# Landing the weight stream of a transformer layer by 4 MB transfers in three buffers instead of 2 MB transfers in six, with the query groups moved between the key groups

## The chip, the cores and the metric

The kernel runs on the 8 cores of one Trainium2 chip. A time is the device time of the slowest core in microseconds (us). All eight cores run the same program; each reads its own full copy of the weights and does the rows of its own 64 tokens.

## What is computed

One transformer layer, float32 throughout, sequence 512, model width 2048, batch 1. Cut to what matters:

```
mod = silu(c) @ w_ada + b_ada                      # 6 parts of 2048
h   = rms_norm(x, norm1_w) * (1 + scale1) + shift1
q_a, k_a, v_a, q_f, k_f, v_f, f_logit, g_a, g_f = split(h @ w_in)
y_a = sliding_window_attention(rope(norm(q_a)), rope(norm(k_a)), v_a, sinks) @ w_o_swa
y_f = forgetting_attention(norm(q_f), norm(k_f), v_f, log_sigmoid(f_logit + b)) @ w_o_fox
x   = x + gate1 * ((sigmoid(g_a) * y_a + sigmoid(g_f) * y_f) @ w_out)
h2  = rms_norm(x, norm2_w) * (1 + scale2) + shift2
g, u = split(h2 @ w_ffn_in)                        # 5632 each
out = x + gate2 * ((silu(g) * u) @ w_ffn_out)
```

Each core needs the keys and values of "forgetting attention" (FoX) for all 512 tokens, and everything else for its own 64 tokens only (128 for the window's keys).

## The kernel before

**The stream.** All large weights are cut into units of 1 MiB: 128 partitions x 2048 floats, four blocks of 512 columns. There are 328 units: 96 of `w_ada` ("ada units", a0 to a95) and 232 others ("w units", w0 to w231). `UNITS` fixes their order. Two neighbours lie together in memory, 16384 B per partition, and land by one 2 MiB transfer (`pair<-stream`) issued by SP (line 347). Six pair buffers form a ring of 12 MiB. SP walks the pairs in order; before it issues pair m it waits until both units of pair m-6 have been used (lines 331 to 338: `ada_used` from PE, `ada_mac` from VectorE, `unit_done` from PE). From the pair that holds the first unit of group `yf3` on there are two more buffers, which lie where FoX keys were; SP waits once for the end of FoX for these (`p_out`, line 328).

**The first stretch.** Ada units a0 to a31 are multiplied on PE (line 446, 8 matmul records each), and give the halves of scale1 and shift1. `turn_half` (line 454) turns a finished half, VectorE adds the bias (line 919), ScalarE then applies it to eight of the sixteen blocks of `hid` (line 735, `h_ready`): blocks 0 to 7 need a0 to a15, blocks 8 to 15 need a16 to a31. SP also lands x (4 MiB, in four) and two small tables, behind pairs 0 to 2 in its queue. The order of the stream is a0 to a15, w0, w1, a16 to a31, then w2.

**Key and value groups.** Units w0 to w15 are the four groups kv0 to kv3. A kv unit (line 469) is 32 matmul records against all 512 tokens. PE works in program order: a0 to a15, w0, w1, eight blocks of the forget gate (`gates`, line 463), a16 to a31, and then w2, w3, and so on. kv unit q of a group needs blocks of `hid` up to 4(q+1). From w3 on each kv unit has four ada units ahead of it in the stream; VectorE multiplies and sums these (line 909, two instructions each), GpSimd adds two halves (line 379), PE sums over partitions in the middle of a kv unit (line 432). ScalarE copies finished groups out of PSUM, squares them for the norm, and copies turned keys.

**After the keys.** w16 to w19 (`kva`) are the keys and values of the window. Then come "row groups" of four units, qa0, qa1, qf0, qf1 (queries), gate0 to gate7, with 8 matmul records a unit (line 574) for the core's 64 tokens; then the output projections ya and yf, wo, the 22 groups of the first feed-forward matrix and fo0 to fo3. A finished row group is copied out by ScalarE (`evict`, line 793) and turned by PE (`flip`, line 586) two units later. Attention lies at fixed units among the gate groups: window scores at `SWA_S`, four FoX steps at `FOX_S`, seven units apart; FoX products are line 696, scores lines 677 to 679. A flip result is used at a further delay (`USE_V`, `USE_S`).

**The end.** The last pair lands as one unit and then four blocks of 256 KiB with a semaphore each, so that PE can start on each block of the last unit as it lands.

Of the kernel before, what the change touches and what calls it, by code (L numbers as in the profile page):

```python
# [7 lines left out]
P = 128  # L8
# [8 lines left out]
S = 512  # L17
# [25 lines left out]
PITCH = 2 * UNIT + 256  # L43
# [14 lines left out]
GROUPS = ([(f"kv{g}", UK) for g in range(4)] + [("kva", UK)] + [(n, UK) for n in ("qa0", "qa1", "qf0", "qf1")]  # L58
# [6 lines left out]
for _name, _n in GROUPS:  # L65
# [4 lines left out]
KV_UNITS = 4 * UK  # L70
ROWS = [n for n, _ in GROUPS[5:]]
# [7 lines left out]
UNITS = ([("a", a) for a in range(2 * ADA_STEPS)] + [("w", w) for w in range(EARLY)]  # L79
         + [("a", a) for a in range(2 * ADA_STEPS, A_HEAD)])  # L80
# [31 lines left out]
def lag(name, steps):  # L112
    if name in (f"wo{OG - 1}", f"fo{OG - 1}"):
# [14 lines left out]
KVA_E, QA_E, QF_E = LAST["kva"], LAST["qa1"], LAST["qf1"]  # L128

SWA_S = QF_E + 4  # L130
FOX_S = [QF_E + n for n in (10, 17, 24, 31)]
# [4 lines left out]
ATT_AT = KVA_E + 14  # L136

KEYS_AT = {UK * (g + 1) + 1 + t: (UK * g + 2 * t, UK * g + 2 * t + 1) for g in range(2) for t in range(2)}

assert len(UNITS) % 2 == 0  # L140
PAIRS_N = len(UNITS) // 2
PAIR_SLOT, PAIR_BEFORE, PAIR_USES = ring(PAIRS_N, RAW_RING // 2, MORE_RAW // 2, AT["w", FIRST["yf3"]] // 2)
RAW_SLOT = [2 * PAIR_SLOT[n // 2] + n % 2 for n in range(len(UNITS))]
# [16 lines left out]
def build(nc, x_t, cols_in, wf_in, stream_in, core_in, att_in, out):  # L160
    with ExitStack() as ctx:
# [17 lines left out]
        pair = [next_at(f"pair{i}", 2 * UNIT) for i in range(RAW_RING // 2)]  # L179
# [9 lines left out]
        def param(name, i=0, n=None):  # L189
# [24 lines left out]
        st_of = at("st_of", ST + 4 * KD * OWN + 4 * HQ * OWN, HQ * OWN)  # L214
        st_h2 = at("st_h2", ST + 4 * KD * OWN, KD * OWN)
# [13 lines left out]
        pair += [at(f"pair{RAW_RING // 2 + i}", KF + 8 * i * UNIT, 2 * UNIT) for i in range(MORE_RAW // 2)]  # L229
        raw = [t[:, e * UNIT:(e + 1) * UNIT] for t in pair for e in range(2)]  # L230
# [12 lines left out]
        q_raw, q_sq = ([next_at(f"{n}{i}", S) for i in range(2)] for n in ("q_raw", "q_sq"))  # L243
# [29 lines left out]
        raw_landed = [sem(f"raw_landed{i}") for i in range((RAW_RING + MORE_RAW) // 2)]  # L273
# [16 lines left out]
        q_copied, q_summed, q_rooted, q_inverted, q_spread, q_scaled, qa_ready, qf_ready = (  # L290
            sem(n) for n in ("q_copied", "q_summed", "q_rooted", "q_inverted", "q_spread", "q_scaled", "qa_ready", "qf_ready"))
# [31 lines left out]
        def _(sp):  # L323
            sp.dma_start(cols[:], cols_in).then_inc(cols_landed, 16)
            for m in range(PAIRS_N):
                if PAIR_BEFORE[m] is None and m >= RAW_RING // 2:

                    sp.wait_ge(p_out, PAIRS)
                elif m >= RAW_RING // 2:

                    for used, j in UNITS[2 * PAIR_BEFORE[m]:2 * PAIR_BEFORE[m] + 2]:
# [6 lines left out]
                slot = PAIR_SLOT[m]  # L338
                if m == PAIRS_N - 1:

                    sp.dma_start(raw[2 * slot], stream_in[m, :, 0:UNIT]
                                 ).then_inc(raw_landed[slot], 16)
                    for j in range(UK):
                        sp.dma_start(cut(raw[2 * slot + 1], j, UN), stream_in[m, :, UNIT + j * UN:UNIT + (j + 1) * UN]
                                     ).then_inc(last_landed[j], 16)
                else:
                    sp.dma_start(pair[slot][:], stream_in[m, :, 0:2 * UNIT]).then_inc(raw_landed[slot], 16)
                if m in (0, 1):
# [71 lines left out]
        def _(pe):  # L420
            mm = nc.tensor.matmul

            def landed(n):
                pe.wait_ge(raw_landed[RAW_SLOT[n] // 2], 16 * PAIR_USES[n // 2])
# [47 lines left out]
            def kv_unit(w):  # L472

                g, q = divmod(w, UK)
# [28 lines left out]
            for w in range(EARLY):  # L503
                kv_unit(w)
            pe.wait_ge(wf_ready, 1)
            pe.wait_ge(x_rooted, 1)
            gates(range(HB))
            for a in range(2 * ADA_STEPS, A_HEAD):
                ada(a)
                if a == 3 * ADA_STEPS + 1:  # L510
                    turn_half(2)
            turn_half(3)

            def turn_keys(h):
# [8 lines left out]

            for w in range(EARLY, KV_UNITS):
                kv_unit(w)
                if w == UK - 1:
                    gates(range(HB, KD)).then_inc(f_done, 1)
                if w == UK:

                    pe.wait_ge(f_copied, 1)  # L530
                    for t in range(TB):
                        last = mm(bank[F_BANK][:, t * HQ:(t + 1) * HQ], lhsT=cut(f_rows, t, P), rhs=f_pick, start=True,
                                  stop=True)
                    last.then_inc(f_turned, 1)
                for hh in KEYS_AT.get(w, ()):
                    turn_keys(hh)

            def row_unit(w):
# [29 lines left out]
                for j in range(UK):  # L568
# [4 lines left out]
                    o = bank[r % 2][k % 2 * OWN:(k % 2 + 1) * OWN, :]  # L573
# [3 lines left out]
            def flip(name):  # L577
# [3 lines left out]
                if r >= 2:  # L581
                    pe.wait_ge(flip_used[r % 2], r // 2)
                if r == 1:
                    pe.wait_ge(ka_scaled, 1)
                for j in range(UK):
                    last = mm(bank[FLIP_BANK[r % 2]][:, j * OWN:(j + 1) * OWN], lhsT=cut(rows[r % 2], j, P), rhs=dup,  # L586
# [8 lines left out]
            for w in range(KV_UNITS, NW):  # L595
                if w <= KVA_E:
                    for i in SUMS_AT.get(w, ()):
                        sum_half(i)
                    landed(AT["w", w])
                    if w == FIRST["kva"]:  # L600

                        pe.wait_ge(z_ready, 1)
                    for j in range(UK):
# [22 lines left out]
                for job, e in enumerate((QA_E, QF_E)):  # L626
                    if w == e + 5:

                        for used in flip_used:
                            pe.wait_ge(used, job + 1)  # L630
# [8 lines left out]
                    if w == e + 7:  # L639
# [72 lines left out]
        def _(act):  # L712
# [25 lines left out]
            def copy_sums(g):  # L738
# [465 lines left out]
```

## Time and profile before

| | us |
|---|---|
| median of 3 runs | 1064.66 |
| lowest and highest | 1061.33, 1065.16 |
| the profiled execution, its time | 1062.65 |
| the same, span of its slowest core (core 5) | 1060.8 |
| spans of the eight cores | 1051.6 to 1060.8 |
| PE busy in core 5 | 858.1 (81%) |
| VectorE busy | 212.9 (20%) |
| bytes moved by DMA in core 5 | 350.22 MB |

The time of an execution is a little over its longest span. Busy PE time is an upper view of PE's work, because matmuls overlap. The DMA share is the mean busy share of the core's 16 DMA engines; the rate beside it is what they moved. PE's clock is given as a share of 2.4 GHz: 0.50 is 1.2 GHz.

### The profile page before, as it was taken

To read this page: it belongs to the slowest core of one execution; us is meant where nothing else is said; L and a number is where in the kernel's file an instruction comes from. 1 tells how busy PE (TensorE), PEld (TensorE's weight loads), DVE (VectorE), ACT (ScalarE), POOL (GpSimd) and SP (SyncE) were. 2 spreads that over 40 slices of the span, in tenths; PEclk is the share of its full clock that TensorE was granted. 3 is DMA by queue.
4 is the path that set the end of the run, shared out by engine and by line. 5 is a ranking of instruction groups with operands and counts; after the bars stand their busy time and mean duration, and the time that the engine had idled before them with its cause. 6 is when DMAs were issued, how large, how long until landed. Compare 5 with 4: busy or idle time off the path is not lost.

```text
span 1060.8 us, 9294 instructions; the slowest of 8 cores (1051.6 to 1060.8 us)
## 1 busy us (share of the span) xinstructions
PE 858.1 (81%) x3362; PEld 363.4 (34%) x3362; DVE 212.9 (20%) x279; ACT 120.1 (11%) x261; POOL 30.5 (3%) x28
## 2 busy tenths in 40 slices
PE   3768879999999849788988877877767777877778
PEld 0223234544544313343434333333223223322222
DVE  0220036766656650110000102000000000000000
ACT  1302022113100001021112100100000000000000
POOL 0000000000000001010000000000000000000000
PEclk9858969999999969999999988989989999888877
DMA  9999699999999999999999999999999999999995
GB/s 279 331 334 332 203 339 340 331 338 338 342 342 338 340 342 336 340 340 341 338 343 340 341 339 338 338 337 342 334 340 340 342 339 341 342 343 337 338 342 185
DMA packets 25962, 350.22 MB, mean 330 GB/s; under 512 B 2880, under 2 KB 3776, under 8 KB 4416
## 3 DMA queue, kind: packets, MB, share of 16 engines
q1 hardware_dynamic: 25920, 349.64, 97.3%
q8 instruction: 29, 0.48, 0.2%
q14 instruction: 13, 0.11, 0.0%
HBM read 349.10 MB, written 0.52 MB: 330 GB/s over the span
## 4 chain that ended last, share of the span: by engine, by line
DMA 65%; PE 32%; issue 1%; ACT 1%; DVE 0%; SPq 0%; ACTq 0%; DVEq 0%
DMA pair<-stream 65%; PE bank L469 19%; PE bank L574 8%; PE bank L446 1%; PE bank L432 1%; PE bank L586 1%; PE bank L696 1%; PE bank L497 0%; ACT hid L735 0%; PE bank L463 0%; PE bank L454 0%; PE bank L521 0%; PE bank L677 0%; PE bank L678 0%; PE bank L679 0%
## 5 line engine op out<-in xcount | busy, mean ns | idle before, releaser
L574 PE MATMUL bank<-pair,st_h 128*64 128x512 f32 x1088 | 275.4, 649 | 84.1 <-DMA pair<-stream 80.9
L469 PE MATMUL bank<-pair,hid 128*128 128x512 f32 x544 | 248.5, 616 | 28.7 <-DMA pair<-stream 21.7
L574 PEld LDWEIGHTS bank<-pair,st_h 128*64 128x64 f32 x1088 | 88.9, 147 | 236.0 <-issue 235.0
L469 PEld LDWEIGHTS bank<-pair,hid 128*128 128x128 f32 x544 | 105.8, 198 | 159.6 <-issue 159.6
L909 DVE SCALAR_TENSOR_TENSOR acc<-pair,cact,acc 128x1024 f32<-128x1024 f32 x112 | 137.5, 1286 | 76.1 <-DMA pair<-stream 76.1
L574 PE MATMUL bank<-pair,st_u 128*64 128x512 f32 x352 | 99.0, 716 | 27.7 <-DMA pair<-stream 27.7
L793 ACT ACTIVATE rows<-bank 128x512 f32<-128x512 f32 x50 | 29.9, 598 | 418.1 <-PE bank L574 418.1
L446 PE MATMUL bank<-pair,cact 128*32 128x512 f32 x256 | 43.5, 817 | 39.2 <-DMA pair<-stream 39.2
L586 PEld LDWEIGHTS bank<-core,rows 128*128 128x128 f32 x400 | 50.2, 197 | 44.7 <-issue 44.7
L574 PEld LDWEIGHTS bank<-pair,st_u 128*64 128x64 f32 x352 | 31.4, 160 | 90.7 <-issue 90.5
L586 PE MATMUL bank<-core,rows 128*128 128x64 f32 x400 | 57.1, 287 | 2.0 <-ACT rows L793 2.0
L1085 DVE TENSOR_TENSOR st_u<-bank,silu_g 128x256 f32<-128x256 f32 x11 | 4.7, 425 | 266.6 <-PE bank L586 266.6
L574 PE MATMUL bank<-pair,st_m 128*64 128x512 f32 x128 | 32.4, 644 | 10.4 <-DMA pair<-stream 10.4
L446 PEld LDWEIGHTS bank<-pair,cact 128*32 128x32 f32 x256 | 9.0, 129 | 66.4 <-issue 66.4
L1094 DVE SCALAR_TENSOR_TENSOR result<-bank,mod,x 128x64 f32<-128x64 f32 x16 | 3.4, 278 | 125.9 <-PE bank L586 125.9
L379 POOL TENSOR_TENSOR acc<-acc,acc 128x1024 f32<-128x1024 f32 x8 | 18.7, 2343 | 224.7 <-DVE acc L909 224.7
L574 PE MATMUL bank<-pair,st_of 128*64 128x512 f32 x64 | 16.3, 656 | 3.9 <-DMA pair<-stream 3.9
L574 PEld LDWEIGHTS bank<-pair,st_m 128*64 128x64 f32 x128 | 9.9, 144 | 26.6 <-issue 26.4
L906 DVE TENSOR_SCALAR acc<-pair,cact 128x1024 f32<-128x1024 f32 x16 | 16.8, 1092 | 8.6 <-DMA pair<-stream 8.2
L497 PE MATMUL bank<-sq,ones 128*128 128x512 f32 x32 | 17.0, 658 | 0.7 <-ACT sq L721 0.6
L919 DVE TENSOR_TENSOR mod<-bank,cols 128x8 f32<-128x8 f32 x4 | 0.7, 165 | 83.4 <-PE bank L454 83.4
L432 PEld LDWEIGHTS bank<-ones,acc 128*128 128x128 f32 x128 | 15.6, 192 | 4.1 <-issue 4.1
(146 smaller groups left out, 299.5 us busy)
## 6 DMA issues: line engine op xcount, KB each, us to landing
pair<-stream SPq DMA_DIRECT2D x163, 2048.0 KB, 34.7
hid<-x_t SPq DMA_DIRECT2D x4, 1024.0 KB, 20.8
pair<-stream SPq DMA_DIRECT2D x1, 1024.0 KB, 38.5
pair<-stream SPq DMA_DIRECT2D x4, 256.0 KB, 38.8
att<-att SPq DMA_DIRECT2D x1, 576.0 KB, 29.5
out<-result SPq DMA_DIRECT2D x4, 128.0 KB, 22.2
core<-core SPq DMA_DIRECT2D x1, 231.0 KB, 34.9
cols<-cols SPq DMA_DIRECT2D x1, 80.0 KB, 2.5
```

What stands on the lines that cost most here:

```text
L379: g.tensor_tensor(even[:], even[:], odd[:], ALU.add).then_inc(ada_added, 1)
L432: last = mm(o, lhsT=cut(acc[i % 2][0], b, P), rhs=ones[:, 0:1], start=True, stop=True)
L446: last = mm(o, lhsT=cact[:, AK * step + e, None].to_broadcast([P, 32]), rhs=cut(raw[RAW_SLOT[n]], at_, UN), start=step == 0, stop=step == ...
L469: return mm(o, lhsT=cut(hid, k)[:, toks], rhs=cut(raw[RAW_SLOT[AT["w", w]]], j, UN), start=k == 0, stop=k == KD - 1)
L497: mm(bank[X_BANK][:], lhsT=all_ones, rhs=sq[k % 2][:], start=k == 0, stop=k == KD - 1).then_inc(x_summed, 1)
L574: last = mm(o, lhsT=cut(st, k, OWN), rhs=cut(raw[slot], j, UN), start=k < 2, stop=k >= n * UK - 2)
L586: last = mm(bank[FLIP_BANK[r % 2]][:, j * OWN:(j + 1) * OWN], lhsT=cut(rows[r % 2], j, P), rhs=dup, start=True, stop=True)
L696: last = mm(bank[O_BANK][:, h * OWN:(h + 1) * OWN], lhsT=vf[:, v0:v0 + DH], rhs=prob_t[i % 2][:, t * P + hh * OWN:t * P + (hh + 1) * OWN], ...
L793: do(rows[r % 2][:], bank[r % 2][:], ACT.Copy).then_inc(evicted, 1)
L906: v.tensor_scalar(dst, src, c, None, ALU.mult).then_inc(ada_mac, 1)
L909: v.scalar_tensor_tensor(out=dst, in0=src, scalar=c, in1=dst, op0=ALU.mult, op1=ALU.add).then_inc(ada_mac, 1)
L1085: v.tensor_tensor(cut(st_u, g, UK * OWN), f, silu_g[:], ALU.mult).then_inc(u_ready, 1)
```

## The change

Four neighbours lie together (`TOGETHER = 4`), 32768 B per partition, and land by one 4 MiB transfer into one of three buffers (plus one from `yf3` on). SP issues set m when all four units of set m-3 have been used. The bytes, their number and the ring's 12 MiB stay. The groups' order is now kv0, qa0, kv1, qa1, kv2, qf0, kv3, qf1, kva, so the w numbers shift: w0 to w3 kv0, w4 to w7 qa0, w8 to w11 kv1, and so on; kva is w32 to w35. From kv1 on, five ada units stand ahead of each kv unit and none among row groups or kva. w0 stands ahead of a20 and w1 ahead of a28, in the stream and in PE's program. The sets of the first stretch are thus:

```
set 0..4: a0..a19       set 5: w0 a20 a21 a22    set 6: a23 a24 a25 a26   set 7: a27 w1 a28 a29
set 8: a30 a31 w2 a32   set 9: a33 a34 a35 w3    set 10: w4 w5 w6 w7      set 11: a36..a39
set 12: a40 w8 a41 a42  set 13: a43 a44 a45 w9   set 14: a46..a49         set 15: a50 w10 a51 a52 ...
```

The query rows are copied out of bank 4 into space of the later `st_oa`/`st_of` and squared after kva; FoX steps stand four units apart, ending at the same unit as before. ScalarE issues the transfer of the attention tables (`att`) instead of SP. The last set lands as three units in one transfer and then the four 256 KiB blocks. The diff, cut:

```
-PITCH = 2 * UNIT + 256
+TOGETHER = 4
+PITCH = TOGETHER * UNIT + 256
-GROUPS = ([(f"kv{g}", UK) for g in range(4)] + [("kva", UK)] + [(n, UK) for n in ("qa0", "qa1", "qf0", "qf1")]
+Q_GROUPS = ("qa0", "qa1", "qf0", "qf1")
+GROUPS = ([(n, UK) for g in range(4) for n in (f"kv{g}", Q_GROUPS[g])] + [("kva", UK)]
...
-EARLY = 2
-SHARES = [0] * (EARLY + 1) + [4] * (KV_UNITS - EARLY - 1) + [4, 4, 4, 0]
+EARLY_AT = (2 * ADA_STEPS + 4, A_HEAD - 4)
+SHARES = [0 if w <= EARLY or not IS_KV[w] else 4 if w < LAST["kv0"] + 2 else 5 for w in range(KVA_E + 1)]
...
+Q_JOB = (KVA_E + 5, KVA_E + 9)
-SWA_S = QF_E + 4
-FOX_S = [QF_E + n for n in (10, 17, 24, 31)]
+SWA_S = KVA_E + 13
+FOX_S = [SWA_S + n for n in (6, 10, 14, 18)]
...
@@ SP
-            for m in range(PAIRS_N):
-                if PAIR_BEFORE[m] is None and m >= RAW_RING // 2:
+            for m in range(SETS):
+                if SET_BEFORE[m] is None and m >= RAW_RING // TOGETHER:
                     sp.wait_ge(p_out, PAIRS)
...
-                    for used, j in UNITS[2 * PAIR_BEFORE[m]:2 * PAIR_BEFORE[m] + 2]:
+                    for used, j in UNITS[TOGETHER * SET_BEFORE[m]:TOGETHER * (SET_BEFORE[m] + 1)]:
...
-                    sp.dma_start(raw[2 * slot], stream_in[m, :, 0:UNIT]
-                                 ).then_inc(raw_landed[slot], 16)
+                    body = (TOGETHER - 1) * UNIT
+                    sp.dma_start(sets[slot][:, 0:body], stream_in[m, :, 0:body]).then_inc(raw_landed[slot], 16)
...
-                    sp.dma_start(pair[slot][:], stream_in[m, :, 0:2 * UNIT]).then_inc(raw_landed[slot], 16)
+                    sp.dma_start(sets[slot][:], stream_in[m, :, 0:TOGETHER * UNIT]).then_inc(raw_landed[slot], 16)
...
-                if m == AT["w", ATT_AT] // 2:
-                    sp.wait_ge(unit_done, KVA_E + 1)
-                    sp.dma_start(att[:], att_in).then_inc(att_landed, 16)
@@ PE
-            for w in range(EARLY):
-                kv_unit(w)
-            pe.wait_ge(wf_ready, 1)
-            pe.wait_ge(x_rooted, 1)
-            gates(range(HB))
             for a in range(2 * ADA_STEPS, A_HEAD):
+                for w in range(EARLY):
+                    if a == EARLY_AT[w]:
+                        kv_unit(w)
+                if a == EARLY_AT[-1]:
+                    pe.wait_ge(wf_ready, 1)
+                    pe.wait_ge(x_rooted, 1)
+                    gates(range(HB))
                 ada(a)
@@ ScalarE
+            def keep_q(r):
+                job, half = divmod(r, 2)
+                act.wait_ge(flip_done, r + 1)
+                do(cut(q_raw[job], half, UK * OWN), bank[4][:, 0:UK * OWN], ACT.Copy).then_inc(flip_used[r % 2], 1)
...
+                    act.dma_start(att[:], att_in).then_inc(att_landed, 16)
```

## Rows read from the trace of the kernel before

**Rows 1.** Page, part 2: rate in 40 slices of 26.5 us

```profile
GB/s 279 331 334 332 203 339 340 331 338 338 342 342 338 340 342 336 340 340 341 338 343 340 341 339 338 338 337 342 334 340 340 342 339 341 342 343 337 338 342 185
```

**Rows 2.** Page, part 4: chain of work that ended last, by engine

```profile
DMA 65%; PE 32%; issue 1%; ACT 1%; DVE 0%; SPq 0%; ACTq 0%; DVEq 0%
```

**Rows 3.** Windows of core 5; last three columns: PE clock, DMA share, GB/s

```profile
100.00:166.30 66.30, 54.72 (x230) 21.43 (x229) 14.13 (x15) 6.96 (x10) 1.04 (x1) 0.82 0.86 284
0.00:166.30 166.30, 117.63 (x439) 42.50 (x440) 27.84 (x37) 28.33 (x41) 2.12 (x9) 0.81 0.93 305
110.00:115.00 5.00, 5.00 (x27) 1.63 (x29) 0.00 (x0) 0.00 (x0) 0.00 (x0) 1.00 0.00 0
116.00:130.00 14.00, 10.24 (x96) 3.39 (x88) 0.34 (x2) 0.60 (x1) 0.00 (x0) 0.96 1.01 294
400.00:1040.00 640.00, 512.92 (x2255) 213.22 (x2256) 35.07 (x101) 59.40 (x124) 9.62 (x11) 0.91 1.00 340
```

**Rows 4.** Waits of the DMA queue of SP: total, times, longest

```profile
SPq L337 <- PE bank L469: 257.4, 20, 22.8
SPq L328 <- PE bank L696: 12.1, 1, 12.1
```

**Rows 5.** Timeline of PE, core 5: start, us, instruction, idle before

```profile
72.72 3.64 PE L446 MATMUL bank<-pair,cact 128*32 128x512 f32 x16 [3.17 <-DMA pair<-stream]
82.57 30.40 PE L469 MATMUL bank<-pair,hid 128*128 128x512 f32 x64 [3.50 <-ACT hid L735]
112.90 1.92 PE L463 MATMUL bank<-hid,st_f 128*32 128x512 f32 x16
114.64 8.77 PE L446 MATMUL bank<-pair,cact 128*32 128x512 f32 x80
137.04 3.64 PE L446 MATMUL bank<-pair,cact 128*32 128x512 f32 x16 [2.03 <-DMA pair<-stream]
141.59 1.84 PE L454 MATMUL bank<-core,ada_rows 128*128 128x2 f32 x8 [0.91 <-ACT ada_rows L730]
146.94 30.64 PE L469 MATMUL bank<-pair,hid 128*128 128x512 f32 x64 [3.51 <-ACT hid L735]
249.19 20.85 PE L469 MATMUL bank<-pair,hid 128*128 128x512 f32 x48
```

**Rows 6.** Page, part 6: the stream's transfers, issue to landing

```profile
pair<-stream SPq DMA_DIRECT2D x163, 2048.0 KB, 34.7
```

**Rows 7.** Windows of core 1, beside others that had run dry

```profile
112.00:118.00 6.00, 6.00 (x60) 1.82 (x56) 0.00 (x0) 0.00 (x0) 0.00 (x0) 1.00 1.05 418
```

**Rows 8.** Windows of core 5, while x_t was landing and after

```profile
20.00:45.00 25.00, 18.32 (x57) 5.11 (x56) 0.00 (x0) 9.40 (x14) 0.29 (x1) 0.86 0.99 331
45.00:70.00 25.00, 14.54 (x72) 3.87 (x72) 13.32 (x19) 1.34 (x3) 0.00 (x0) 0.68 1.00 335
```

**Rows 9.** Timeline of PE, later: a sum, rows, flip, FoX

```profile
217.36 1.84 PE L432 MATMUL bank<-ones,acc 128*128 128x1 f32 x16
527.78 3.65 PE L574 MATMUL bank<-pair,st_h 128*64 128x512 f32 x16
531.37 1.10 PE L586 MATMUL bank<-core,rows 128*128 128x64 f32 x8
550.55 1.02 PE L678 MATMUL bank<-kf,qf 128*128 128x512 f32 x2
563.23 0.61 PE L592 MATMUL bank<-core,prob 128*128 128x128 f32 x4
568.31 1.95 PE L696 MATMUL bank<-prob_t,vf 128*128 128x64 f32 x16
```

**Rows 10.** Timeline of PE at the end

```profile
1046.71 8.63 PE L574 MATMUL bank<-pair,st_u 128*64 128x512 f32 x32 [1.07 <-DMA pair<-stream]
```

**Rows 11.** Windows of core 5 at the end

```profile
1050.00:1052.00 2.00, 2.00 (x11) 0.68 (x9) 0.00 (x0) 0.00 (x0) 0.00 (x0) 0.81 0.19 69
```

**Rows 12.** Page, part 5: VectorE's half steps of the ada units

```profile
L909 DVE SCALAR_TENSOR_TENSOR acc<-pair,cact,acc 128x1024 f32<-128x1024 f32 x112 | 137.5, 1286 | 76.1 <-DMA pair<-stream 76.1
```

More of the change, by code:

```diff
@@ L112, in lag @@
 def lag(name, steps):
+    if name in Q_GROUPS:
+        return -1
     if name in (f"wo{OG - 1}", f"fo{OG - 1}"):
@@ L177, in next_at @@
             return t
-        pair = [next_at(f"pair{i}", 2 * UNIT) for i in range(RAW_RING // 2)]
+        sets = [next_at(f"set{i}", TOGETHER * UNIT) for i in range(RAW_RING // TOGETHER)]
         ones = next_at("ones", 1)
@@ L228, in build @@
         k_rows = [at(f"k_rows{b}", VF + (TB + b) * T, UN) for b in range(TB)]
-        pair += [at(f"pair{RAW_RING // 2 + i}", KF + 8 * i * UNIT, 2 * UNIT) for i in range(MORE_RAW // 2)]
-        raw = [t[:, e * UNIT:(e + 1) * UNIT] for t in pair for e in range(2)]
+        sets += [at(f"set{RAW_RING // TOGETHER + i}", KF + 4 * TOGETHER * i * UNIT, TOGETHER * UNIT) for i in range(MORE_RAW // TOGETHER)]
+        raw = [t[:, e * UNIT:(e + 1) * UNIT] for t in sets for e in range(TOGETHER)]
         ACC = VF + HQ * T
@@ L593, in turn @@
                 last.then_inc(sem_, n)
[L595 to L598, printed above, removed]
+            for w in range(EARLY, NW):
+                if w <= KVA_E and IS_KV[w]:
+                    kv_unit(w)
+                    if w == LAST["kv0"]:
+                        gates(range(HB, KD)).then_inc(f_done, 1)
+                    if w == FIRST["kv1"]:
+                        pe.wait_ge(f_copied, 1)
+                        for t in range(TB):
+                            last = mm(bank[F_BANK][:, t * HQ:(t + 1) * HQ], lhsT=cut(f_rows, t, P), rhs=f_pick,
+                                      start=True, stop=True)
+                        last.then_inc(f_turned, 1)
+                    for hh in KEYS_AT.get(w, ()):
+                        turn_keys(hh)
+                elif FIRST["kva"] <= w <= KVA_E:
                     landed(AT["w", w])
@@ L608, in _ @@
                     row_unit(w)
+                for r in range(4):
+                    if w == FLIP_Q[r]:
+                        flip(Q_GROUPS[r])
                 for name in ending(w, FLIP):
@@ L625, in _ @@
                     last.then_inc(logs_turned, 1)
[L626 to L630, printed above, removed]
+                for job, e in enumerate(Q_JOB):
+                    if w == e:
+                        pe.wait_ge(q_squared, job + 1)
                         if job == 0:
@@ L812, in _ @@
                     do(kass[:], kass[:], ACT.Sqrt, bias=eps[:], scale=1.0 / DH).then_inc(ka_rooted, 1)
+                    for job in range(2):
+                        for used in flip_used:
+                            act.wait_ge(used, job + 1)
+                        do(q_sq[job][:], q_raw[job][:], ACT.Square).then_inc(q_squared, 1)
                 if w == KVA_E + 6:
@@ L940, in _ @@
                 modulation(i)
-            for w in range(EARLY, KV_UNITS):
+            for w in range(EARLY, KVA_E + 1):
                 for a in range(BEFORE[w], BEFORE[w + 1]):
@@ L967, in _ @@
                                         ).then_inc(k_normed, 1)
-            for w in range(KV_UNITS, NW):
-                if w <= KVA_E:
-                    for a in range(BEFORE[w], BEFORE[w + 1]):
-                        ada(a)
+            for w in range(KVA_E + 1, NW):
                 for i in MOD_AT.get(w, ()):
@@ L1145, in units, with together @@
     return w.reshape(k // (UK * P), UK, P, n // UN, UN).transpose(3, 0, 2, 1, 4).reshape(n // UN, k // (UK * P), P, UNIT)
[L1148 to L1150 removed]
+def together(stream, ada):
+    out = np.zeros((SETS, P, PITCH), np.float32)
     for n, (kind, i) in enumerate(UNITS):
[L1152 removed]
+        out[n // TOGETHER, :, n % TOGETHER * UNIT:(n % TOGETHER + 1) * UNIT] = (ada if kind == "a" else stream)[i]
     return out
@@ L1185 @@
     wf = w_in[:, FL0:G0].reshape(KD, P, HQ).transpose(1, 0, 2).reshape(P, KD * HQ)
-    shared = {"cols": np.ascontiguousarray(params), "wf": np.ascontiguousarray(wf), "stream": paired(stream, ada)}
+    shared = {"cols": np.ascontiguousarray(params), "wf": np.ascontiguousarray(wf), "stream": together(stream, ada)}
     maps = []
```

189 lines of the change are left out of this document (95 added, 94 removed).

## The prediction

> **What bounds the kernel now.** The strip of DMA rates comes first [rows 1]: 336 to 344 GB/s in nearly every slice, with three holes: the first slice (279), the fifth (203, from 106 us on) and the last (185). The chain of waits agrees: 65% of the span is DMA [rows 2]. The windows put numbers on it: 340 GB/s at a DMA share of 1.00 from 400 to 1040 us, but 284 GB/s from 100 to 166.3 us, with zero bytes from 110 to 115 us and 294 GB/s from 116 to 130 us [rows 3]. So the kernel is the stream's bytes at 340 GB/s plus the holes, and a change is worth what it does to the rate, to the holes and to the work after the last byte. The second hole costs 66.3 x (1 - 284/340) = 10.9 us. The SP queue's waits name its cause: one wait of 22.8 us for the kv units of line 469 [rows 4], and PE's timeline shows w0 and w1 running from 82.57 to 112.97 us [rows 5]; the seventh pair from there needs their buffer. Elsewhere PE is behind in places, but the DMA share stays 1.00, so that costs nothing.
>
> **The change part by part.**
>
> *Rate.* A unit is 1.049 MB, 3.1 us at 340 GB/s. Halving the number of transfers could save a fixed cost of each. But a 2 MiB transfer takes 34.7 us from issue to landing [rows 6] and 6.2 us of the stream, so five others are queued behind it, and the share of 1.00 leaves no gap to close. Core 1 reached 418 GB/s with the same 16 KiB rows from 112 to 118 us [rows 7], when other cores had run dry: rows of 16 KiB can go a quarter faster than 340, so what holds them at 340 is shared between the cores, which longer rows don't relieve. The window in which the 8 KiB rows of x land (20 to 45 us) has 331 GB/s, the next 335 [rows 8]: 1.2% at most for rows half as long. I take 0; the ends are the slices' own spread of about 1% each way, 10 us either side.
>
> The Trainium skill, DMA: Bandwidth & Descriptors, section "Bandwidth", speaks for the change: it has one transfer of 1 MB at 341 GB/s and one of 16 MB at 425, and its section "Anatomy of one DMA — SWDGE (gpsimd) path" fits 2.0 us plus bytes over 436 GB/s. By that fit, an estimate, one transfer of 4.19 MB takes 11.6 us where two of 2.10 MB take 13.6. Taken whole, that is 15% of the stream, some 900 us in all; with the trace's share of 1.00 and 34.7 us of queue it gets a chance of 0.01, inside B's.
>
> *The first sets.* x's second half now lies behind 8 MiB of stream, not 4, so it lands some 12.5 us later and VectorE has normalized `hid` some 10 us later, near 70 us. It is needed only when a0 to a15 are done, which is at 80, since set 3 is used whole from 72.7: hidden under the ada units; without that cover it would cost those 10. SP's releases for sets 3 to 7 come at some 31, 57, 66, 80 and 92 us, with one or two sets still queued each time: nothing.
>
> *The hole moves.* I follow PE. Set 3 is the byte of the old pair 7, whose units PE starts at 72.72 us [rows 5]. Set 5 (w0) is 8 units later: 72.7 + 8 x 3.1 = 97.5; I take 97. The old w0 and w1 together took 30.40 us from an idle PE; warm, 48 records take 20.85, so a warm unit is 13.9 us and a start from idle adds 2.6 [rows 5]. Ada units warm are 8.77/10 = 0.9 us, the gate blocks 1.9, a turn 1.84 at the half clock granted there (0.50, the 1.2 GHz level) and some 1.0 at 2.4 GHz. From a31's end (137.04 + 3.64) to w2's start (146.94) were 6.3 us (copy, turn, bias, four blocks on ScalarE) [rows 5]; with the turn at full clock I take 5.3. Then:
> w0 97 to 113.5; a20 to a22 to 116.2; a23 to a26 with a turn to 120.9; set 7 is there at 97 + 25 = 122; a27, w1 to 136.8; gates, a28, a29 to 140.5; a30, a31 to 142.3; w2 starts 147.6 after an idle stretch and ends 147.6 + 13.9 + 2.8 = 164.3.
> The ring: set 8 goes out when set 5 is used (116.2), set 9 at 120.9, set 10 at 140.5, set 11 only when w2 is done: 164.3. From release to first bytes were 2.2 us before (112.97 to about 115.2, with nothing moved up to 115 [rows 3]), so set 11 flows from 166.5. Sets 0 to 10 with x and the tables are 48.4 MiB = 50.7 MB. The kernel before has moved 305 x 166.3 = 50.7 MB at 166.3 us [rows 3]. At 100 us 50.7 - 66.3 x 0.284 = 31.9 MB have been moved, so unhindered the bytes of set 10 end at 100 + 18.8/0.337 = 156, so a hole of about 10 us opens at 156 in place of the one at 106: nothing is gained, 0.2 us is lost. Ends: w2 4 us earlier or later, so -4 to +4.
>
> *The slow restart.* After its hole the old kernel moved 294 GB/s for 14 us [rows 3], 1.9 us below 340. At 166.3 it has paid this; the new one has it still ahead: +1.9 (0 to 4). Set 12 waits for w3, 164.3 + 13.9 = 178.2, bytes from 180.4; set 11 at 294 GB/s lasts 166.5 + 14.3 = 180.8 and hides that wait. With a fast restart it would cost 1.6.
>
> *Query groups between keys, shares of five.* In the stretch of a kv group the stream now takes 28 units, 86.8 us, PE 4 x 13.9 + 4 x 1.83 (half of the 3.65 of two row units [rows 9]) + sums of 1.84 and turns, some 73 us: PE fits. The ring is what is tight. Taking the landing of the set of w8 as t, w8 with a sum ends t+15.7, w9 and a turn t+30.7; bytes queued reach t+37 less 3 to 4 us, and 2.2 go to the restart. (The 3 to 4: when pair 7 has landed, 72.7 us, that is 20.4 MiB = 21.4 MB; but 31.9 - 27.3 x 0.336 = 22.7 MB had been moved, so the mean of the 16 engines is 1.3 MB, 3.9 us, ahead of the slowest.) That leaves a margin of about 0.7. VectorE's ten half steps at 1.29 us [rows 12] are 12.9 of 18.5 us, and each set of four ada units alone 10.3. I take 0; 0 to 3 us for three such groups, more in a rival. ScalarE's and VectorE's moved steps (copies, squares, `q_rms`) lie beside the stream; ScalarE's issue of `att` stands before two copies which wait for nothing late. SP loses an `att` issue and half the stream's issues, all beside its own waits: nothing.
>
> *FoX four units apart.* Per set of four units PE has 2 x 3.65 row units, a flip 1.1, three score products of 1.02, a turn of 0.6 and products of 1.95 [rows 9]: 14.0 against 12.4 of stream, a lag of 1.6 for each of two sets. The single wait of SP for `p_out` (12.1 us before [rows 4], harmless, since the three pairs of w76 to w81, 18.6 us, were queued) now stands in front of set 44, with one set, 12.4 us, queued. `p_out` follows the landing of set 42 by 3.65 + 1.1 + 1.95 + a lag of about 2 = 8.7; bytes flow 2.2 later, at 10.9. That is before 12.4 but after the mean engine runs out: 0.5 (0 to 3).
>
> *The end.* Before, pair 162 landed at 1046.71 and PE ran four units without a wait in 8.63 us [rows 10], although the last bytes came till about 1052 [rows 11]. Now PE can't begin before three of the last four units are there, one unit later: +3.1, and the same four units follow; the idle stretch ahead of them is 4 us, not 1.07, for which I add 0.2: +3.3 (1 to 6). What comes after (copy, flip, the last output) is unchanged.
>
> Sum: 0 + 0.2 + 1.9 + 0 + 0.5 + 3.3 = 5.9, say 6.3 with 0.4 for set 12. That is on the profiled execution's 1062.65, 1068.95. The median of the runs is 2.0 higher than the profiled one, so I forecast 1064.66 + 6.3 = 1071.
>
> **The rivals.** A change of under 0.5%, 5.3 us, can't be told from none: 1059.3 to 1070.0 is "same".
> A, the forecast: the hole only moves and the end is longer; 1068 to 1075. Chance 0.41.
> B, the rate: long rows run 1% better between shared neighbours, as the slices of 343 GB/s show to be possible. -10.3 + 6.3: 1060.7. For it: nobody has shown what the shared limit is. Against: [rows 7, 8]. Chance 0.18.
> C, the hole closes: set 5 lands earlier, or w2's inputs are ready sooner, so that PE stays ahead of the ring. Then 10.9 us come back: 1064.7 - 10.9 + 3.8 = 1057.6. For it: w0 and w1 no longer run back to back, and no wait of SP for both at once is left. Against: PE's own chain from 97 to 164.3 has 5 us of idleness only. Chance 0.12.
> D, no change: the restart runs at full rate and the body lands early enough that the end costs 1: 0.2 + 0.5 + 1.0 = 1.7, 1066.4. For it: a core that restarts early runs fast, as core 1 did [rows 7]. Against: core 5, the slowest, got 294 GB/s [rows 3]. Chance 0.17.
> E, much slower: three buffers are too few where two kv sets follow each other. Place: SP's wait for the set of w9 (and w11, w17, w19, w25, w27); it decides once PE needs over 37 - 3.5 - 2.2 = 31.3 us for both, 0.6 more than I have. At 2 us each for six sets that is 12 us less the 4 of A's uncertain terms: about 1079. Chance 0.12.
>
> **How the numbers follow.** Faster by over 0.5% takes most of C, and the better part of B: 0.18. Same: the rest of B, D and the low edge of A: 0.37. Slower: most of A and E: 0.45. The range reaches from C's 1058 to E's 1079; A's own is 1068 to 1075.
>
> **What would show it.** The strip of rates: slice 5 at 335 or more and slices 6 and 7 low (156 to 181 us). SP's longest wait for line 469, ending near 164 us, with w2 ending there. The rate from 400 to 1040 us: 340, or 343 for B. SP's `p_out` wait with a window under 300 GB/s near 560 to 590 us or none. At the end, a landing of the body with four units unbroken behind it, 3 us more after the last bytes but four. Holes of 2 us each between 200 and 400 us would be E. Rows of 343 GB/s over the whole steady stretch, or no hole at 156 us, would make the forecast wrong.

## The result, and the profile after

The changed kernel takes 1068.13 us (median of 18 executions), the kernel before 1064.25 us beside it (18 executions). The ratio is 1.0039, 95% interval 1.0024 to 1.0055: slower by 4.2 us, 2.6 to 5.9. The forecast was 1071, slower by 6.3. Some executions of every kernel here take some per cent longer (up to 1124 us) while the cores of one die are granted a lower clock; the ratios, and every median and range in the experiments below, leave them out. In the two profiled executions the spans of the eight cores went from 1051.6 to 1060.8 us before to 1061.4 to 1066.4: the slowest core lost 5.6 us, the mean core 7.9.

The page of the profile after (strip of 40 slices of 26.7 us, then packets), and the chain:

```profile
GB/s 287 327 333 339 334 285 207 319 340 332 331 336 338 339 339 329 335 341 344 340 340 331 330 337 336 344 342 342 342 340 345 341 344 341 345 340 342 342 342 193
DMA packets 14153, 350.21 MB, mean 328 GB/s; under 512 B 1568, under 2 KB 2464, under 8 KB 3104
...
DMA 56%; PE 40%; issue 1%; ACT 1%; DVE 1%; SPq 0%; ACTq 0%; DVEq 0%
```

The fifth slice, 203 in [rows 1], is whole now (334); the sixth to eighth (285, 207, 319) have the hole, 133 to 213 us. It moved later and grew. The chain of waits has 56% DMA and 40% PE instead of 65% and 32% [rows 2]: PE's steps stand on the chain for longer. Slices from the 26th on stand at 340 to 345 where the old strip had 334 to 343. Windows of core 0, the slowest; the last three columns are PE's clock, DMA share and GB/s:

```profile
0.00:166.30 166.30, 107.60 (x431) 39.32 (x432) 23.57 (x33) 28.14 (x41) 2.50 (x9) 0.86 0.93 305
...
160.00:165.00 5.00, 5.00 (x13) 2.18 (x12) 0.00 (x0) 0.00 (x0) 0.00 (x0) 1.00 0.01 3
165.00:170.00 5.00, 5.00 (x13) 2.28 (x12) 0.00 (x0) 0.00 (x0) 0.00 (x0) 1.00 0.30 105
...
180.00:185.00 5.00, 5.00 (x30) 1.33 (x30) 2.04 (x2) 2.68 (x10) 0.00 (x0) 1.00 0.71 275
...
200.00:400.00 200.00, 172.88 (x525) 83.01 (x524) 117.12 (x111) 21.93 (x58) 12.85 (x5) 0.91 1.00 336
400.00:640.00 240.00, 218.85 (x947) 98.64 (x947) 46.04 (x75) 35.49 (x77) 14.66 (x13) 0.96 0.99 336
640.00:1040.00 400.00, 305.97 (x1287) 117.13 (x1285) 13.57 (x43) 23.07 (x43) 0.00 (x0) 0.88 1.00 342
```

Up to 166.3 us the new kernel has moved just what the old one had (305 GB/s in both, [rows 3]), but it has its restart ahead. From 200 to 640 us it runs at 336 against 340, and after 640 at 342. The loss up to 400 us shows as single windows in which the core's DMA engines are partly idle, in core 3 for instance:

```profile
260.00:265.00 5.00, 5.00 (x14) 1.94 (x12) 0.00 (x0) 0.60 (x1) 0.00 (x0) 1.00 0.86 297
265.00:270.00 5.00, 5.00 (x25) 1.74 (x26) 2.35 (x3) 3.99 (x18) 0.00 (x0) 1.00 0.82 229
```

PE's timeline of core 0 shows the chain that sets the hole (start, us, instruction, idle before):

```profile
96.21 16.17 PE L478 MATMUL bank<-set,hid 128*128 128x512 f32 x32 [7.30 <-DMA set<-stream]
...
124.02 15.94 PE L478 MATMUL bank<-set,hid 128*128 128x512 f32 x32
...
150.69 29.97 PE L478 MATMUL bank<-set,hid 128*128 128x512 f32 x64 [3.50 <-ACT hid L764]
```

These are w0, w1, and w2 with w3. The waits of SP's DMA queue (total, times, longest) answer to [rows 4]:

```profile
SPq L350 <- PE bank L478: 260.8, 20, 23.0
...
SPq L341 <- PE bank L725: 18.1, 1, 18.1
```

The mean over the eight cores, worked out from the same windows of both kernels, makes an account; the last column is (difference) x (stretch) / 340:

| stretch, us | before GB/s | after GB/s | cost, us |
|---|---|---|---|
| 0 to 100 | 317.8 | 321.4 | -1.1 |
| 100 to 150 | 289.0 | 335.4 | -6.8 |
| 150 to 200 | 338.5 | 254.8 | +12.3 |
| 200 to 400 | 340.0 | 335.5 | +2.7 |
| 400 to 480 | 339.2 | 334.4 | +1.1 |
| 480 to 640 | 340.1 | 337.9 | +1.0 |
| 640 to 1030 | 339.8 | 342.0 | -2.5 |

That is 6.7 us, of the mean core's 7.9; the rest is the end. It is an account of one execution of each kernel.

### The profile page after: what moved, and what is told of

It is laid out like the page before. It is cut to its first block, busy times and chain, and to the rows that moved or that the text cites. A ratio compares the mean times of both kernels' runs of the same rounds, so it can differ in the third digit from the quotient of the medians.

```text
span 1066.4 us, 9263 instructions; the slowest of 8 cores (1061.4 to 1066.4 us)
## 1 busy us (share of the span) xinstructions
PE 849.8 (80%) x3362; PEld 355.7 (33%) x3362; DVE 213.4 (20%) x279; ACT 119.3 (11%) x259; POOL 32.3 (3%) x28
## 4 chain that ended last, share of the span: by engine, by line
DMA 56%; PE 40%; issue 1%; ACT 1%; DVE 1%; SPq 0%; ACTq 0%; DVEq 0%
DMA set<-stream 53%; PE bank L478 17%; PE bank L581 15%; DMA hid<-x_t 3%; PE bank L600 2%; PE bank L455 1%; PE bank L441 1%; PE bank L506 1%; PE bank L725 1%; PE bank L706 0%; PE bank L708 0%; PE bank L707 0%; PE bank L606 0%; ACT hid L764 0%; PE bank L736 0%
## 5 line engine op out<-in xcount | busy, mean ns | idle before, releaser
L581 PE MATMUL bank<-set,st_h 128*64 128x512 f32 x1088 | 272.9, 647 | 68.8 <-DMA set<-stream 66.2
L478 PE MATMUL bank<-set,hid 128*128 128x512 f32 x544 | 259.1, 636 | 50.1 <-DMA set<-stream 46.6
L478 PEld LDWEIGHTS bank<-set,hid 128*128 128x128 f32 x544 | 109.0, 205 | 188.4 <-issue 188.4
L581 PEld LDWEIGHTS bank<-set,st_h 128*64 128x64 f32 x1088 | 82.9, 147 | 226.1 <-issue 223.8
L944 DVE SCALAR_TENSOR_TENSOR acc<-set,cact,acc 128x1024 f32<-128x1024 f32 x112 | 136.8, 1286 | 88.4 <-DMA set<-stream 88.4
L581 PE MATMUL bank<-set,st_u 128*64 128x512 f32 x352 | 92.9, 686 | 30.2 <-DMA set<-stream 30.2
L455 PE MATMUL bank<-set,cact 128*32 128x512 f32 x256 | 37.2, 717 | 36.1 <-DMA set<-stream 36.1
L581 PEld LDWEIGHTS bank<-set,st_u 128*64 128x64 f32 x352 | 30.6, 157 | 88.6 <-issue 88.3
L581 PE MATMUL bank<-set,st_m 128*64 128x512 f32 x128 | 33.5, 664 | 9.0 <-DMA set<-stream 8.8
L941 DVE TENSOR_SCALAR acc<-set,cact 128x1024 f32<-128x1024 f32 x16 | 19.7, 1272 | 18.4 <-DMA set<-stream 18.1
```

Source lines behind the costliest of these rows:

```text
L455: last = mm(o, lhsT=cact[:, AK * step + e, None].to_broadcast([P, 32]), rhs=cut(raw[RAW_SLOT[n]], at_, UN), start=step == 0, stop=step == ...
L478: return mm(o, lhsT=cut(hid, k)[:, toks], rhs=cut(raw[RAW_SLOT[AT["w", w]]], j, UN), start=k == 0, stop=k == KD - 1)
L581: last = mm(o, lhsT=cut(st, k, OWN), rhs=cut(raw[slot], j, UN), start=k < 2, stop=k >= n * UK - 2)
L941: v.tensor_scalar(dst, src, c, None, ALU.mult).then_inc(ada_mac, 1)
L944: v.scalar_tensor_tensor(out=dst, in0=src, scalar=c, in1=dst, op0=ALU.mult, op1=ALU.add).then_inc(ada_mac, 1)
```

## The experiments

My theory after the comparison: (1) the coarse ring costs, because a 4 MiB buffer comes free only with its fourth unit: the hole, 100 to 200 us, and the dents to 640; (2) something about the large transfers gives 0.7% of rate in the steady part; (3) the end costs 1 to 3 us. The rivals: the new order of groups is what costs; and the higher rate is only a matter of timing. Four kernels went first, on chip 6, beside a single execution of the kernel before (1065.8 us), so I take no ratio there. Three of them ran again on chip 8, beside 20 executions of the kernel before (1050.3 to 1054.9 us, median 1052.8). The last four ran on chip 3, again beside a single one (1072.0 us). The chips differ: the kernel before takes 1064 us in the result above and 1053 on chip 8, so times and rates are set side by side within one chip only, or by the ratio.

**Pairs in the new order.**

```
-TOGETHER = 4
+TOGETHER = 2
```

> The changed kernel with two units per transfer again (16384 B per partition, six buffers of 2 MiB), everything else as changed: the new order of groups, w0 and w1 apart. Theory (coarse sets cost, longer rows give a little back): the hole after w2 shrinks, because a pair is released by two units and not four; 100 to 200 us comes back to some 305 to 315 GB/s, 200 to 400 us to 340, the window 560 to 600 us to 340, 640 to 1040 us falls from 342 to 340, and the end is 3 us shorter: 1062 to 1065 us. Rival (the new order itself costs, not the sets): 1067 to 1069 us with the same rates in 100 to 400 us as the changed kernel.

Measured: median 1068.2 us (1060.4 to 1072.8, four executions), which is the rival's time. Its rates don't decide it: 326 GB/s from 100 to 200 us, clearly over the changed kernel's 295, but 336 from 200 to 400 at granted clocks of 0.84 to 0.86. Again, on chip 8:

> The changed kernel with pairs again, new order kept; the first series of it ran at a low granted clock. Theory (the coarse release costs 4 to 6 us between 100 and 640 us and the late start of the last units 3; long rows give 3 back after 640 us): 1060 to 1064 us, 0.995 to 1.000 of the kernel before, with 338 to 340 GB/s from 200 to 640 us. Rival (the new order costs): 1066 to 1069 us.

Measured: 1047.6 us, the kernel before 1052.8 beside it: ratio 0.9957 (0.9941 to 0.9973), inside the 0.995 to 1.000 expected; the time in us was set for another chip. This kernel differs from the kernel before by all of the change but the grain: the order of groups, w0 and w1 apart, the moved steps of the query rows, the FoX steps nearer together, `att` issued by ScalarE. So these together are faster by 0.4%, the opposite of the first rival; which of them gives it wasn't timed. The mean core has 336 GB/s from 100 to 200 us, 342 from 200 to 400, 341 from 400 to 640 and 342 after it: hardly a hole, and no dents.

**w0 and w1 earlier.** The hole is PE's chain from w0 on, and w0 waits for set 5:

```
-EARLY_AT = (2 * ADA_STEPS + 4, A_HEAD - 4)
+EARLY_AT = (2 * ADA_STEPS, 3 * ADA_STEPS)
```

> The changed kernel with w0 ahead of a16 and w1 ahead of a24 instead of a20 and a28. Theory (the hole from 155 to 168 us is PE's own chain from w0 to w2, and w0 starts at 96 us only because set 5 lands then): w0 starts near 84 us in set 4, PE has a26 to a31 done as they land, w2 starts near 141 us instead of 150.7 and set 11 goes out near 155 instead of 166; the hole loses 8 us and the time is 1059 to 1062 us. Rival (the hole hangs on when blocks 8 to 15 of hid are ready, or the restart costs the same wherever it is): w2 starts after 147 us, time 1065 to 1068 us.

Measured: 1080.6 us (1078.8 to 1090.2, four executions), above both expectations, and 12 above pairs in the same series. Its trace has 312 to 324 GB/s from 200 to 400 us in the cores, with granted clocks of 0.83 and 0.84, where pairs in the same series had 332 to 339 at 0.84 to 0.86. So a ring of three starves when PE is slow, and a ring of six much less. Again:

> Four units together, w0 ahead of a16 and w1 ahead of a24. In the first series cores at a high clock started w2 at 140.5 us, at a low clock the key stretch starved. Theory: 7 to 9 us below the changed kernel, 1059 to 1062 us, ratio to the kernel before 0.995 to 0.999. Rival (what the hole gives back is lost again where the eight cores run closer to PE's pace between 180 and 400 us): 1065 to 1068 us, with under 330 GB/s from 200 to 400 us at a granted clock over 0.9.

Measured: 1057.8 us, ratio 1.0070 (1.0038 to 1.0102). The theory's ratio of 0.995 to 0.999 is missed: the time is 10 us below the changed kernel's, but the kernel before is 11 us faster on that chip too, and the ratio is no better than the changed kernel's 1.0039 (the intervals overlap). The mean rate in 200 to 400 us was 338 GB/s, not under 330, so the rival's mark is missing too; pairs have 342 there on the same chip. What the traces have is a smaller hole: the mean core moved 64.3 MB from 0 to 200 us, against 61.6 in the changed kernel, 7.8 us of stream. As the changed kernel wasn't run on that chip, what part of this is the edit's and what the chip's stays open.

**The end in smaller pieces.**

```
-sp.dma_start(sets[slot][:, 0:body], stream_in[m, :, 0:body]).then_inc(raw_landed[slot], 16)
+sp.dma_start(sets[slot][:, 0:two], stream_in[m, :, 0:two]).then_inc(raw_landed[slot], 16)
+sp.dma_start(sets[slot][:, two:body], stream_in[m, :, two:body]).then_inc(third_landed, 16)
```

> The changed kernel with the last set's first three units landing as two and one, each with its own semaphore, then the four blocks as before. Theory (PE's last four units begin one unit later in the changed kernel): they begin about 3 us before the body would be whole; PE's end stands 2 to 3 us nearer to the last bytes, 1065 to 1066 us. Rival (the last bytes themselves bound the end): under 1 us is gained, 1067 to 1068 us.

Measured: 1079.2 and 1087.3 us in two executions, above both expectations; nothing more can be read from them. With the early w0 and w1, on chip 6 and then on chip 8:

> Both edits, w0 ahead of a16 and w1 ahead of a24, and the last set's body in two transfers. If the two costs lie in different places they add: 8 + 2.5 us off the changed kernel, 1057 to 1060 us, 4 to 7 us below the kernel before. If the chip gives back elsewhere what a shorter hole saves (a rate that falls when eight cores run without pause), it ends no lower than the better of the two alone.

> The same and the last set's body in two transfers: 1 to 3 us below the kernel with the early w0 and w1 alone, 1056 to 1060 us, if the end is bound by PE's last units; within 0.5 us of it if the last bytes bound it.

Measured: 1087.8 us (1081.5 to 1090.6, four executions) in the first, a miss of the 1057 to 1060. Its profiled execution shows, within itself, what PE's clock does to this ring. Cores 3 and 5, 200 to 400 us:

```profile
200.00:400.00 200.00, 168.57 (x508) 80.22 (x507) 123.03 (x115) 22.00 (x58) 15.57 (x6) 0.92 1.00 338
200.00:400.00 200.00, 181.74 (x467) 84.48 (x466) 105.86 (x101) 21.56 (x57) 12.85 (x5) 0.77 0.91 303
```

At a granted clock of 0.92 the DMA share is 1.00; at 0.77 it is 0.91, so the ring of three had at times nothing left to land into. On chip 8 the kernel took 1056.1 us, ratio 1.0031 (1.0021 to 1.0042): by the medians 1.7 us below the early w0 and w1 alone, inside the expected 1 to 3, by the ratios 4, whose intervals touch. So the gain is likely and its size open. PE's timeline of it, core 0, the slowest:

```profile
82.71 17.00 PE L480 MATMUL bank<-set,hid 128*128 128x512 f32 x32 [4.50 <-DMA set<-stream]
...
142.22 29.99 PE L480 MATMUL bank<-set,hid 128*128 128x512 f32 x64 [3.50 <-ACT hid L768]
...
1033.24 15.65 PE L585 MATMUL bank<-set,st_u 128*64 128x512 f32 x64 [2.31 <-DMA set<-stream]
```

w2 starts at 142.2 instead of 150.7, as the theory said (near 141). In the third line the last eight units run without a wait, 15.65 us from the landing of the last set but one, so in this core the end hangs on PE's own work and not on the pieces of the last set.

**Pairs with the early w0 and w1**, the first two edits together:

> Pairs, with w0 ahead of a16 and w1 ahead of a24, in the new order. Theory (a pair ring frees its buffers earlier, so there is little hole left to close in it): 0 to 3 us below the same with pairs alone, 1057 to 1062 us. If long rows are what matters in the steady part, this is 2 to 3 us slower there than four units together, 340 against 342 GB/s from 640 to 1040 us, and the best kernel is the one with four together and both repairs; if the ring's grain matters more, this one is the best.

Measured: 1046.7 us, ratio 0.9940 (0.9927 to 0.9953), 1.0 us below pairs alone, as expected. Windows of its slowest core, 5, and then of core 0 of the four-unit kernel with both edits, same chip, same series:

```profile
640.00:1000.00 360.00, 264.50 (x1139) 103.38 (x1140) 9.71 (x28) 20.16 (x37) 0.00 (x0) 0.92 1.00 342
400.00:640.00 240.00, 221.10 (x998) 99.91 (x996) 31.89 (x76) 37.86 (x82) 11.95 (x12) 0.95 1.00 341
100.00:200.00 100.00, 90.80 (x352) 38.95 (x345) 34.67 (x34) 17.43 (x50) 3.38 (x2) 0.95 1.00 341
200.00:400.00 200.00, 170.71 (x514) 81.20 (x513) 123.38 (x113) 21.55 (x57) 14.82 (x6) 0.94 1.00 343
```

```profile
155.00:160.00 5.00, 5.00 (x13) 2.17 (x12) 0.00 (x0) 0.00 (x0) 0.00 (x0) 1.00 0.10 43
...
640.00:1000.00 360.00, 275.08 (x1174) 106.57 (x1176) 12.29 (x38) 21.68 (x41) 0.00 (x0) 0.90 1.00 344
400.00:640.00 240.00, 221.15 (x970) 99.35 (x970) 38.26 (x73) 36.28 (x79) 11.94 (x12) 0.95 0.99 337
100.00:200.00 100.00, 82.64 (x329) 32.77 (x321) 25.04 (x25) 17.05 (x49) 3.38 (x2) 0.90 0.94 313
200.00:400.00 200.00, 171.91 (x521) 81.89 (x521) 121.70 (x114) 21.93 (x58) 15.56 (x6) 0.92 0.99 336
```

These two differ in the grain of transfers, with the row's length and pitch (the ends land alike). The grain costs 1.0031 - 0.9940 = 0.9%, 9.4 us, and the lines show where: 313 against 341 for 100 us (8.2 us), 336 against 343 for 200 (4.1), 337 against 341 for 240 (2.8), less 344 against 342 for 360 (2.1). Over the mean cores of both these stages come to 6.4, 3.3 and 2.4, less 1.5. Even with w2 at 142 us there is a hole, since its buffer goes out at 157 and the bytes queued before end near 156. In the pair kernel w1's pair and w2's are released on their own, and PE meets w2 already at 134.57 us:

```profile
134.57 30.58 PE L478 MATMUL bank<-set,hid 128*128 128x512 f32 x64 [3.49 <-ACT hid L764]
```

A pair is there for PE sooner than a set of four, and it is freed sooner; which of the two weighs more, no kernel here tells apart.

**The stream alone.**

```
for m in range(SETS):
    if m >= count:
        sp.wait_ge(raw_landed[m % count], 16 * (m // count))
    sp.dma_start(sets[m % count][:], stream_in[m, :, 0:TOGETHER * UNIT]).then_inc(raw_landed[m % count], 16)
```

> The stream alone: all 328 units land in the 12 MiB ring by 2 MiB transfers of 16384 B rows, each issued when the one six before it has landed; everything else of the layer is left out, x and the tables too, and the output is zero. If the steady rate is bound by what the cores share, this has about 340 to 345 GB/s and takes 1000 to 1015 us. If the compute engines' traffic slows the stream, it is faster, 350 GB/s or more.

> The same stream alone by 4 MiB transfers of 32768 B rows in three buffers. Theory (longer rows or larger transfers raise the shared limit a little): 0.5 to 1% more GB/s than with 2 MiB transfers, 5 to 9 us less. Rival (the higher steady rate of the changed kernel came from its timing against PE): within 0.2% of it.

Measured: 1014.5 us by 2 MiB, 1012.0 by 4 MiB: 0.25% less, between the two expectations. The rates decide for the rival: the mean core has 345.5 and 344.9 GB/s from 200 to 400 us, 345.0 and 344.9 from 640 to 1000. Of the 2.5 us 1.1 come from the first 100 us (331 against 327 GB/s). Windows of the slowest core of each, first 2 MiB, then 4 MiB (columns POOL, clock, share, GB/s):

```profile
640.00:1000.00 360.00, 0.00 (x0) 1.00 0.99 344
```

```profile
640.00:1000.00 360.00, 0.00 (x0) 1.00 0.99 345
```

From 180 to 640 us every core of both has 344 to 348. So without compute, rows of 16384 B reach what rows of 32768 B do, and the first stays under the 350 GB/s that would have put the blame for 340 on the compute engines' traffic. The layer moves 5.7 MB more than this stream (350.2 against 344.5: x, the tables, the output), 17 us at 345 GB/s, so my estimate of the least time for its bytes is 1029 us.

**Pairs early, fours late.** If grain costs where the ring is tight and rows pay where it isn't, both can be had:

```
+FROM_SET = AT["w", FIRST["wo0"]] // TOGETHER
+TRANSFERS = [(2 * m, 2, 2 * (m % (RAW_RING // 2))) for m in range(2 * FROM_SET)]
+TRANSFERS += [(TOGETHER * m, TOGETHER, TOGETHER * (3, 0, 1, 2)[(m - FROM_SET) % 4]) for m in range(FROM_SET, SETS)]
```

> The new order with w0 ahead of a16 and w1 ahead of a24, 2 MiB transfers in the six pair buffers up to the last y group, then 4 MiB transfers with 32768 B rows in four set buffers from wo0 on, the last set as two units, one unit and four blocks. Theory (grain costs only where the ring is tight, rows pay everywhere): 100 to 640 us as with pairs, 342 to 344 GB/s after it; 2 to 3 us below pairs with the early w0, ratio to the kernel before 0.990 to 0.993. Rival: what long rows give is only catching up after a late start, then 0.994 as with pairs.

> As the last one, but the memory layout stays in pairs, so each late 4 MiB transfer is made of 256 rows of 16384 B. If the length of the row is what raises the rate, this one has the rate of pairs after 640 us and is 2 to 3 us slower than with 32768 B rows; if the size of the transfer is, it is equal to it.

Measured: 1053.2 us (1047.4 to 1057.9, five executions) with 32768 B rows and 1060.8 (1058.2 to 1063.4, four) with 16384 B rows. Both lie below the one execution of the kernel before, 1072.0, but one gives no ratio. The two can be set side by side: 7.6 us apart by the medians, where 2 to 3 were expected, and 5.0 in the profiled executions (1053.2 and 1058.2). The steady part of the slowest core of each, rows of 32768 B first:

```profile
640.00:1000.00 360.00, 270.70 (x1182) 105.36 (x1180) 12.50 (x39) 22.18 (x42) 0.00 (x0) 0.92 1.00 347
```

```profile
640.00:1000.00 360.00, 292.23 (x1156) 109.88 (x1156) 12.29 (x38) 21.48 (x40) 0.00 (x0) 0.81 0.99 343
```

That is 347 in each of the eight cores, over the 342 to 344 expected, against 342 to 344 in the other kernel: the same transfers of 4 MiB, the same buffers; only the row differs (and with it the pitch, 33792 against 17408 B). So the size of the transfer alone doesn't give the rate. It is 1.1% of some 450 us, 5 us, all of what lies between the profiled executions. The pitch by itself gave little: earlier both kernels land pairs of 16384 B rows at these same two pitches, and from 300 to 400 us the mean core has 346.6 and 345.8 GB/s. The slowest core of each:

```profile
300.00:400.00 100.00, 100.00 (x246) 45.13 (x246) 60.61 (x54) 5.91 (x10) 7.42 (x3) 0.80 1.00 347
300.00:400.00 100.00, 97.60 (x246) 43.92 (x245) 60.93 (x52) 5.90 (x10) 7.42 (x3) 0.82 1.00 346
```

These lines also show pairs at 346 beside full compute, as fast as the stream alone, so whether the late 4 MiB transfers with long rows gain over pairs on this chip, or those made of short rows lose, stays open. The kernel with 32768 B rows may be the best one, but its advantage over pairs with the early w0 wasn't measured on one chip. What is measured cleanly is the latter, 0.6% below the kernel before.

## Why the prediction came out as it did, step by step

*The hole.* Foretold: opens at 156, w2 done at 164.3, bytes again at 166.5. Seen: w2 and w3 from 150.69, so w2 ends near 165.8; nothing in 160 to 165 us, 105 GB/s in 165 to 170, so bytes again near 168. The byte account at 166.3 us came out to the last digit, 305 GB/s in both. w0 came at 96.2 (97), w1 at 124.0 (122.9), w2 at 150.7 (147.6): 3 us late, 2 of them because w1 took 15.9 us and not 13.9: PE had waited 2.5 us just ahead of it and its granted clock was 0.83 from 120 to 140 us.

*The slow restart and set 12.* Foretold 1.9 + 0.4. From 166.3 to 200 us core 0 moved 60.4 - 50.7 = 9.7 MB (321 and 283 GB/s in its two hundreds), the old core 5 61.9 - 50.7 = 11.2 MB: 4.4 us. The term was half of what it is: 1.5 us is the later start, and w3's wait, which I had hidden under the slow restart, shows as a share of 0.71 from 180 to 185 us, 1.4 us; that leaves 1.5 for the slow restart, near the 1.9 foretold.

*Query groups and shares of five.* I took 0 of a range of 0 to 3. It is 2.7 us from 200 to 400 us (335.5 against 340.0 GB/s) and 1.1 from 400 to 480 (334.4 against 339.2), where the last key units still run, to 473 us in core 0: 3.8 in all, outside the range. This step failed: a margin of 0.7 us a group, itself made of estimates, was called nothing, and what the runs show in its place are single windows with DMA shares of 0.82 to 0.96. It is the grain and not the order: on chip 8 pairs in the new order have 342.0 there and 341.8 after 640 us, four units with the early w0 338.0 and 344.1. Rival E had the right place, not the size.

*FoX and `p_out`.* Taken 0.5 (0 to 3), seen 1.0 us from 480 to 640. The wait grew from 12.1 to 18.1 us and the shares fall just where it was foretold (core 0), worth 0.9 us there; on chip 8 the mean core has 327 GB/s from 560 to 600 us with four units and 341 with pairs, both with the early w0:

```profile
580.00:585.00 5.00, 5.00 (x36) 3.30 (x34) 0.42 (x1) 0.88 (x2) 0.00 (x0) 1.00 0.84 328
585.00:590.00 5.00, 5.00 (x28) 2.17 (x26) 0.42 (x1) 0.60 (x1) 0.00 (x0) 1.00 0.92 288
```

*Rate.* Taken 0, seen -2.5 us, 342.0 against 339.8 from 640 to 1030 us; this step failed too, and 342 comes close to the 343 that the forecast had named as a sign of being wrong. Rival B had the sign and not the size. The gain is there on each chip: four units against pairs, 640 to 1000 us, have 342.2 against 339.8 on chip 6 and 343.9 against 342.5 on chip 8. The argument was half wrong. That rows of 16384 B are not by themselves what holds the rate fits the stream alone (345 GB/s with either row). That longer rows therefore give nothing doesn't follow: with the layer's compute they gave 0.4 to 0.7%, by a cause that no run shows. (Outside its holes the strip of [rows 1] reads 331 to 343, not 336 to 344; nothing rests on it.)

By the fit in the Trainium skill, DMA: Bandwidth & Descriptors, section "Anatomy of one DMA — SWDGE (gpsimd) path", 82 transfers fewer at 2.0 us each would save 164 us, an estimate. With the transfers queued behind each other (36.6 us from issue to landing) it doesn't show here: the stream alone gained 2.5 us in all.

*The end.* Foretold +3.3. The last units of core 0, and the bytes beside them:

```profile
1046.00 7.09 PE L581 MATMUL bank<-set,st_u 128*64 128x512 f32 x32 [1.47 <-DMA set<-stream]
1054.07 7.09 PE L581 MATMUL bank<-set,st_u 128*64 128x512 f32 x32 [0.98 <-DMA set<-stream]
```

```profile
1054.00:1056.00 2.00, 1.93 (x10) 0.92 (x12) 0.00 (x0) 0.00 (x0) 0.00 (x0) 1.00 0.30 111
1056.00:1058.00 2.00, 2.00 (x13) 0.73 (x10) 0.00 (x0) 0.00 (x0) 0.00 (x0) 1.00 0.07 26
```

PE ends at 1061.2, some 4.5 us behind the last bytes of note; before it was 1055.3 and 3.6 [rows 10, 11]. So +1 rather than +3.3. The idle stretch ahead of the last four units, taken as 4 us, was 0.98. The mechanism (one unit later) is seen, but the four units ran at the full granted clock, 7.09 us against 8.63 at 0.81. With that the old end would have been 1.5 us shorter, and the cost of landing later about 2.5.

*The sum.* Against what the rows show, the forecast was too small by 2.1 (restart), 3.8 (keys) and 0.5 (FoX), too large by 2.5 (rate) and 2.3 (end): with these it would have been 7.9, as the mean core's 7.9 in the profiled executions. The slowest core lost 5.6 in these, and the ratio gives 4.2. Why it is less than the mean core's isn't shown: the profiles are one execution of each, in which the cores' spans lay 9.2 us apart before and 5.0 after. The total came out 2 us high by misses of both signs, so its closeness is luck in part and no proof of each term. By the forecast's own bands 0.4% is "same", which had a chance of 0.37, against 0.45 for slower; the measured 4.2 us lies about as near to rival D's 1.7 as to A's 6.3. Of D the small cost of the end is there, the fast restart isn't. Of the other rivals, the rate of B and the starved ring of E are both there, each at a third of its size or less; C's place was right, but in the kernel of four units closing the hole needs more than an earlier w0.

## What to carry to other kernels

When a stream is near its limit, the grain at which a ring lands and is released can matter more than the size of a transfer: with the bytes in flight unchanged, going from six buffers to three cost 9 us of 1050, though it saved half the transfers. Write down for each buffer when its last reader ends and when the bytes already queued run out; if the difference is under the 4 us or so by which such an account is uncertain (3.9 us is the prediction's estimate of how far the mean DMA engine runs ahead of the slowest), count it as a loss. A change that bundles two things should be timed apart: here all of it but the grain won 0.4%, and the grain lost more than that.

## What the runs showed of the hardware

Eight cores that do nothing but stream get 345 GB/s each, with 16384 B and 32768 B rows alike (chip 3). With the layer's compute beside it, the steady part after 640 us had 340 GB/s (chip 6, and the kernel before) to 342.5 (chip 8) with pairs of 16384 B rows, and 342 to 347 with 32768 B rows; on chip 3 pairs reached 346 from 300 to 400 us. What makes the difference stays open. After the pause in the kernel before, the first cores to restart had 406 to 430 GB/s from 112 to 116 us, while others had not yet restarted or only just; with all eight running the mean was 279 and 293 from 120 to 128 us at DMA shares of 0.96 to 1.04, and 336 from 132 us. The changed kernel has 310 and 314 from 190 to 200 us at shares of 0.92 to 1.05. No run shows the cause.
